# Two of seven row blocks of a weight slab's low half ahead of layer norm 1, and three slabs requested in two later steps

## The chip, the cores and the metric

The kernel runs on the eight cores of one Trainium2 chip, four cores on each of two dies. Each core has TensorE (PE: matmuls, with weight loads shown as PEld), VectorE (DVE), ScalarE (ACT), GpSimd (POOL) and SyncE (SP), which issues every DMA of this kernel; sixteen DMA engines per core carry them. The time of an execution is that of its slowest core, in microseconds (us).

## What is computed

One inference step of a decoder layer with 1024 channels: a prompt of 512 tokens and eight decoding samples of one token each. One input projection feeds two token mixers, a dilated sliding-window attention and an RWKV-7 recurrence with a matrix state per head; their outputs are concatenated and projected, then come a residual with layer norm 1, a gated convolutional feed-forward network of width 2816, and layer norm 2.

```python
def decoder_layer(x, ...):
    h, k_new, v_new, wkv_T = token_mixer(x, ..., w_in, ..., w_out)
    x1 = layer_norm(ALPHA * x + h, ln1_g, ln1_b)
    f, conv_T = conv_ffn(x1, conv_prev, w_ffn_in, conv_w, conv_b, w_ffn_out)
    y = layer_norm(ALPHA * x1 + f, ln2_g, ln2_b)

def conv_ffn(x, conv_prev, w_ffn_in, conv_w, conv_b, w_ffn_out):
    hu = x @ w_ffn_in
    gate_pre, up = hu[..., :D_FF], hu[..., D_FF:]
    c = depthwise_conv3(concat(conv_prev, gate_pre), conv_w) + conv_b
    return (silu(c) * up) @ w_ffn_out, ...
```

## The kernel before

Every core computes 64 prompt rows of the output, two halo rows and one sample (67 rows). Products are made in three parts: a float32 operand is split into a high half (a rounded copy, made by ScalarE) and a low half (original minus high, made by VectorE), and high x high, low x high and high x low are added in PSUM.

The program has one hand-written instruction list per engine. The stages in order of time: the input projection over 17 weight tiles; two waves of the RWKV recurrence, each with two blocks of 128 tokens, while the attention heads run between their steps; the output product over two slabs; layer norm 1; eleven slabs of the first FFN product; five of the second; layer norm 2.

In each wave a triangular matrix is inverted in six steps (numbered i = 0 to 11 over both waves, STEPS = 12). A step is a "halving" product (TensorE `banks<-xx,at`, in the last step of a wave `banks<-xx,off`), a "doubling" product (`banks<-xt,pc_...`, last `banks<-xt,pp`) and a transpose. Each halving product raises the semaphore `q_ps` twice, so `q_ps` reaches 22 at the end of step i = 10. ScalarE's copies of the transposes and its "diagonal" copies (line 997) raise `x_ready`, 14 per wave, so it is 28 when the diagonal copies of the second wave end. VectorE's `xt_ready` reaches 24 at the end of the inverse. Beside steps 9 and 10, `own_scores` (line 2138) raises `sc_ps` to 1 and 2.

The late weights are 18 slabs of 128 partitions x 4096 float32 (2 MB; the last one half of that): slabs 0 and 1 for the output product, 2 to 12 for the first FFN product (L_FF = 2), 13 to 17 for the second. A slab of the first FFN product has eight row blocks of 512 columns, of which seven are split (SPLIT_K = 7, 3584 columns) and one is used whole. Slab 0 lies alone (`first_float`), slabs 1 to 3 in a ring of three (`raw`), slabs 4 and 5 in `raw_late` and `raw_last`; slab l >= 5 is asked for when the product that uses slab l - 5 is done.

SyncE asks for slabs 0 to 3 together once the attention is done (line 676), slab 4 at the end of the inverse (line 680), then waits for the state and `y_ready` (line 683), and asks for `xo` (the rows of x for the residual), the two parameter rows of layer norm 1 broadcast to 80 partitions (`lnp`), `cstate` (the old rows of the convolution), two state outputs, and slabs 5 and on. All of these go through one DMA queue in the order of the program. `xo` and `cstate` each add 16 to `xo_landed`.

ScalarE makes the high halves: of slab 0 beside steps 10 and 11 (line 1047), of slabs 1, 2 and 3 from line 1078 on, of slab 4 behind the high halves of x1. VectorE makes the low halves of slab 0 behind the inverse and of slab 1 ahead of layer norm 1 (line 1623). At line 1651 it waits for `xo_landed` 32, and `norm(0, xo)` begins with z = ALPHA * xo + product, half by half, each behind its part of the output product (`out_half`, `slab_used`). After the norm come the low halves of x1, then those of slabs 2, 3 and 4 (line 1657), each whole. TensorE keeps itself busy during the norm with four products on constants (line 2296), transposes x1 (line 2300), and in `ff_product(0)` multiplies slab 2 in the order high x high, whole block, low x high, and, behind `slab_lo`, high x low (line 2325).

In SBUF the tiles `xo`, `z`, `x1`, `lnp`, ... lie over `kx`, `vx`, `kkx`, `bx`, which the recurrence reads until step 10.

Of the kernel before, what the change touches and what calls it, by code (L numbers as in the profile page):

```python
# [8 lines left out]
F32 = mybir.dt.float32  # L9
F32R = mybir.dt.float32r  # L10
ALU = mybir.AluOpType
# [5 lines left out]
D = 1024  # L17
# [4 lines left out]
AW = H * HD  # L22
# [10 lines left out]
NR = 80  # L33
# [6 lines left out]
NB = T // P  # L40
NLEV = 7
STEPS = NB // 2 * (NLEV - 1)
# [41 lines left out]
HIGH = 3  # L84
# [5 lines left out]
L_FF, L_DOWN = N_OUT, N_OUT + N_FF  # L90
N_LATE = N_OUT + N_FF + N_DOWN
RAW = 3
# [2 lines left out]
WARM_START, WARM_LN, WARM_CHAIN = 5, 4, 3  # L95
SPLIT_K = 7
LAST = N_LATE - 1


def shape_constants():  # L100
# [43 lines left out]
def layer(nc, a):  # L144
    perm = ExitStack()

    def sem(name):
        return perm.enter_context(nc.semaphore(name))

    def sb(stack, name, shape, dt=F32):  # L150
        return stack.enter_context(nc.sbuf_tensor(name, shape, dt))
# [126 lines left out]
            first_low = first_slab  # L278
    r2c = ExitStack()
    xo = sb(r2c, "xo", [NR, D])  # L280
    z = sb(r2c, "z", [NC, D])
    x1 = sb(r2c, "x1", [NC, D])
    lnp = sb(r2c, "lnp", [NR, 2, D])
    x1_hi = sb(r2c, "x1_hi", [P, KT, NC], F32R)
    x1_lo = sb(r2c, "x1_lo", [P, KT, NC], F32R)
    cstate = sb(r2c, "cstate", [P, FT, 2])
# [50 lines left out]
    def slab_place(l, first, ring, late, last):  # L337
        k = (l - 1) % RING
        return first[:, :] if l == 0 else ring[:, k, :] if k < RAW else (late, last)[k - RAW][:, :]

    def slab_raw(l):

        return slab_place(l, first_slab, raw, raw_late, raw_last)

    def slab_low_half(l):

        return slab_place(l, first_low, slab_lows, late_low, last_low)

    def slab_high_half(l):
        return s_hi[:, (l - 1) % HIGH, :] if l else first_high[:, :]  # L350

    def wait_landed(engine, l):
        k = (l - 1) % RING if l else RING
        engine.wait_ge(slab_landed[k], 16 * ((l - 1) // RING + 1) if l else 16)

    def split_size(l):

        return SPLIT_K * AW if L_FF <= l < L_DOWN else slab_size(l)

    def slab_size(l):  # L360
        return SLAB if l < N_LATE - 1 else SLAB * (FT - DOWN_K * (N_DOWN - 1)) // DOWN_K
# [84 lines left out]
    slab_lo = sem("slab_lo")  # L446
    slab_landed = [sem(f"slab_landed{k}") for k in range(RING + 1)]
    y_ready = sem("y_ready")
    xo_landed = sem("xo_landed")
    ln1_landed = sem("ln1_landed")  # L450
# [62 lines left out]
    x_ready = sem("x_ready")  # L513
# [39 lines left out]
    q_ps = sem("q_ps")  # L553
# [7 lines left out]
    sc_ps = sem("sc_ps")  # L561
# [40 lines left out]
    def _(sp):  # L602
# [7 lines left out]
        for q in range(4):  # L610
            x = slice(X_EDGES[q], X_EDGES[q + 1])
# [54 lines left out]
        def slab(l):  # L666
            n = slab_size(l)
            if l == RING:

                sp.wait_ge(slab_used, 1)  # L670
            if l > RING:

                sp.wait_ge(slab_used, l - RING + 1)
            sp.dma_start(slab_raw(l)[:, 0:n], a["late"][l, :, 0:n]).then_inc(slab_landed[(l - 1) % RING if l else RING], 16)

        for l in range(RAW + 1):
            slab(l)

        sp.wait_ge(xt_ready, 2 * STEPS)
        slab(RAW + 1)  # L680

        sp.wait_ge(state_ready, NB)
        sp.wait_ge(y_ready, 1)
        sp.dma_start(xo[:, :], a["xo"]).then_inc(xo_landed, 16)
        for k, n in enumerate(("ln1_g", "ln1_b")):
            sp.dma_start(lnp[:, k, :], a[n].broadcast_to([NR, D])).then_inc(ln1_landed, 16)
        sp.dma_start(cstate[:, :, :], a["cstate"]).then_inc(xo_landed, 16)
        for p in range(2):
            sp.dma_start(a["wkv_out"][rows(p)], s0[rows(p), :, rows(p)]).then_inc(outs, 16)
# [9 lines left out]
        for k in range(2):  # L699
            x = slice(AW * k, AW * k + AW)  # L700
# [48 lines left out]
    def _(ac):  # L749
# [319 lines left out]
        def slab_high(l):  # L1069
            n = split_size(l)  # L1070
            wait_landed(ac, l)
            if l > HIGH:
                ac.wait_ge(slab_used, l - HIGH + 1)
            ac.activation(slab_high_half(l)[:, 0:n], slab_raw(l)[:, 0:n], ACT.Copy).then_inc(slab_hi, 1)  # L1074
# [86 lines left out]
        slab_high(L_DOWN + HIGH + 1)  # L1161
        for l in range(L_DOWN + HIGH + 2, LAST):
            slab_high(l)
# [4 lines left out]
    def _(ve):  # L1168
# [9 lines left out]
        def tt(out, a0, a1, op):  # L1178
            return ve.tensor_tensor(out, a0, a1, op)  # L1179
# [11 lines left out]
        for q in range(4):  # L1191
            x = slice(2 * q, 2 * q + 2)
# [87 lines left out]
        for s in range(1, N_SLOT):  # L1280
# [39 lines left out]
            if s == 14:  # L1320
# [7 lines left out]
                for i, x in enumerate((sgw[:, :, XC - 1], kkx[:, :, XC - 1], bx[:, :, XC - 1], kown[:, :, OT], rfm[:, :, OT])):  # L1328
                    ins = ve.tensor_copy(scol[:, i, :], x)
# [184 lines left out]
        def chain_s(n):  # L1514

            flat = ktv[n // 2][:, n % 2, :].rearrange("p (c v) -> p c v", c=CC)
            ve.wait_ge(s_ps, n + 1)
            link(tt(flat, flat, banks[:, 6, :].rearrange("p (c v) -> p c v", c=CC), ALU.add))
            if n == NB - 1:

                ve.wait_ge(y_ps, 1)
            tt(s0[:, :, :], flat, dmask[:, :, :], ALU.mult).then_inc(state_ready, 1)
            own(state_ready)
# [81 lines left out]
        ve.tensor_copy(yy[:, :, OT:NC], scol[:, 6, :].unsqueeze(2)).then_inc(y_ready, 1)  # L1605
        own(y_ready)
        chain_s(NB - 1)
        def slab_low(l):
            n = split_size(l)
            ve.wait_ge(slab_hi, l + 2)  # L1610
            tt(slab_low_half(l)[:, 0:n], slab_raw(l)[:, 0:n], slab_high_half(l)[:, 0:n].bitcast(F32), ALU.subtract)\
                .then_inc(slab_lo, 1)

        ve.wait_ge(gn_sq, 1)
        link(tt(yy[:, :, :], gg[:, :, :], banks[:, 7, 0:CC * NC].rearrange("p (c t) -> p c t", c=CC), ALU.mult))
# [5 lines left out]
        own(mixb_ready)  # L1621
        tt(mix_lo[:, CC:KT, :], yy[:, :, :], mix_hi[:, CC:KT, :].bitcast(F32), ALU.subtract).then_inc(mixb_ready, 1)
        slab_low(1)

        def norm(i, res):

            out = (x1, z)[i]
            for k in range(2):
                x = slice(AW * k, AW * k + AW)
                if k:  # L1630
                    ve.wait_ge(slab_used, (N_OUT, N_LATE)[i])
                else:
                    ve.wait_ge(out_half, i + 1)
                ins = ve.scalar_tensor_tensor(z[:, x], res[0:NC, x], ALPHA, banks[0:NC, (5 - k, 2 + k)[i], :], ALU.mult, ALU.add,
                                              accum_out=lst[:, 5 * k:5 * k + 1])
            link(ins)

            ve.tensor_scalar(lst[:, 1:2], lst[:, 0:1], lst[:, 5:6], -1.0 / D, ALU.add, ALU.mult).then_inc(ln_cen, 1)
            own(ln_cen)
            ve.wait_ge((ln1_landed, ln2_landed)[i], 32)  # L1640
            centred = (out, x1)[i]
            link(stt(centred[:, :], z[:, :], lst[:, 1:2], lnp[0:NC, 0, :], ALU.add, ALU.mult))
            ve.wait_ge(ln_root, i + 1)
            link(ve.reciprocal(lst[:, 4:5], lst[:, 3:4]))
            for k in range(2):
                x = slice(AW * k, AW * k + AW)
                stt(out[:, x], centred[:, x], lst[:, 4:5], lnp[0:NC, 1, x], ALU.mult, ALU.add).then_inc(ln_done, 1)
            own(ln_done)
            own(ln_done)

        ve.wait_ge(xo_landed, 32)
        norm(0, xo)
        for k in range(2):
            ve.wait_ge(x1_split, (1, 3)[k])
            tt(x1_lo[:, 4 * k:4 * k + 4, :], banks[:, 4 + k, 0:4 * NC].rearrange("p (c t) -> p c t", c=4),
               x1_hi[:, 4 * k:4 * k + 4, :].bitcast(F32), ALU.subtract).then_inc(x1_low, 1)
        for l in range(L_FF, L_FF + HIGH):
            slab_low(l)

        def ff_conv(i):  # L1660
# [35 lines left out]
        for i in range(N_FF):  # L1696
            if i:
                ff_conv(i - 1)
            slab_low(L_FF + HIGH + i)
            if i >= 2:  # L1700
                ff_low(i - 2)
            if i:
                ff_gate(i - 1)
# [4 lines left out]
        slab_low(L_DOWN + HIGH + 1)  # L1708
        for l in range(L_DOWN + HIGH + 2, LAST):
            slab_low(l)  # L1710
# [3 lines left out]
    def _(pe):  # L1714
        def mm(out, l, r, start=True, stop=True):
            return pe.matmul(out, l, r, start=start, stop=stop)  # L1716
# [546 lines left out]
        def slab_ready(l):  # L2263
            pe.wait_ge(slab_hi, l + 2)
            pe.wait_ge(slab_lo, l + 2)
# [83 lines left out]
        for j in range(N_DOWN):  # L2349
            if j == 1:  # L2350
                ff_turn(N_FF - 1)
            l = L_DOWN + j
            if l < LAST:
                slab_ready(l)
            else:
                wait_landed(pe, LAST)
                pe.wait_ge(hh_ready, N_FF)
            n = min(DOWN_K, FT - DOWN_K * j)
            for m in range(2):
                for k in range(n):  # L2360
                    if l == LAST:
                        ins = mm(banks[0:NC, 2 + m, :], hh[:, k, :], slab_raw(l)[:, k * D + m * AW:k * D + (m + 1) * AW],
# [111 lines left out]
```

## Time and profile before

| what | us |
|---|---|
| time before, median of 3 runs | 401.08 (399.36 to 402.98) |
| the profiled execution | 402.7 |
| its span on the slowest core (core 2) | 400.9 |
| spans of the eight cores | 393.5 to 400.9 |
| TensorE busy on core 2 | 380.5 (95%) |
| VectorE busy on core 2 | 282.0 (70%) |
| ScalarE busy on core 2 | 213.1 (53%) |

The profile gives one execution. A row of the timeline holds the start and the length in us, the engine, the line, the operation, the tiles as out<-in, shapes, the number of merged instructions, and in brackets the idle time before the first of them with what ended it; "issue" there means that nothing the profile shows was waited for. A line can be that of a helper (L1716 is every matmul, L1179 every tensor-tensor operation of VectorE), so stages are told apart by tiles. The granted clock is the share of TensorE's full clock that it was given in a stretch: 1.00 is 2.4 GHz and 0.50 is 1.2 GHz.

### The profile page before, as it was taken

How to read it: one execution, taken by the hardware profiler on the slowest of the kernel's cores; microseconds unless marked ns; L12 is line 12 of the kernel's file. 1: busy time of each engine (PE TensorE's matmuls, PEld its weight loads, DVE VectorE, ACT ScalarE, POOL GpSimd, SP SyncE). 2: the span in 40 equal slices, each digit the busy share in tenths (PEclk: the TensorE clock that was granted, in tenths of full speed). 3: DMA queues.
4: the chain of work that ended last, by engine and by line, in shares of the span. 5: the costliest groups of instructions: out<-in, count | busy, mean ns of one | idle time of the engine just before them, and what ended most of it. 6: DMA issues, size and time to landing. Idle time of an engine off the chain costs nothing.

```text
span 400.9 us, 9168 instructions; the slowest of 8 cores (393.5 to 400.9 us)
## 1 busy us (share of the span) xinstructions
PE 380.5 (95%) x3917; PEld 302.0 (75%) x3917; DVE 282.0 (70%) x436; ACT 213.1 (53%) x305; POOL 20.8 (5%) x23
## 2 busy tenths in 40 slices
PE   7999999999999998899999999899988999999992
PEld 3899999999999886778688788798544555556550
DVE  1768963799775384687654767457889699989934
ACT  3576544464355354433425223527556999998801
POOL 0000000000000430100000010000200000000400
PEclk9999999999999999999999999859999999999997
DMA  7953143353020240101000019991967999999500
GB/s 219 321 239 106 56 157 109 125 200 100 23 90 2 73 121 15 30 15 30 15 2 2 16 25 350 335 320 61 285 213 251 323 333 348 339 330 337 220 2 27
DMA packets 11141, 61.82 MB, mean 154 GB/s; under 512 B 2774, under 2 KB 3186, under 8 KB 8156
## 3 DMA queue, kind: packets, MB, share of 16 engines
q1 hardware_dynamic: 11100, 61.23, 45.8%
q8 instruction: 31, 0.51, 0.5%
q14 instruction: 10, 0.08, 0.1%
HBM read 60.37 MB, written 0.85 MB: 153 GB/s over the span
## 4 chain that ended last, share of the span: by engine, by line
PE 82%; DVE 8%; ACT 5%; DMA 3%; issue 1%; SPq 1%; ACTq 0%; DVEq 0%
PE banks L1716 77%; DVE slab_lows L1179 3%; DMA w_raw<-in_w 3%; PE banks L1968 1%; ACT xx L994 1%; PE banks L2038 1%; PE banks L1929 1%; PE banks L2342 1%; ACT hu L1091 1%; DVE jtmp L1617 0%; DVE sscore L1376 0%; PE banks L1832 0%; SPq L612 0%; DVE off L1463 0%; DVE x L1182 0%
## 5 line engine op out<-in xcount | busy, mean ns | idle before, releaser
L1716 PE MATMUL banks<-x_hi,w_hi 128*128 128x258 f32 x272 | 76.5, 288 | 1.0 <-ACT x_hi L847 0.7
L1716 PE MATMUL banks<-x_lo,w_hi 128*128 128x258 f32 x272 | 76.5, 283 | 0.6 <-DVE x_lo L1179 0.6
L1716 PE MATMUL banks<-x_hi,w_lo 128*128 128x258 f32 x272 | 76.7, 284 | 0.0
L1716 PEld LDWEIGHTS banks<-x_hi,w_hi 128*128 128x128 f32 x272 | 50.6, 189 | 3.7 <-issue 2.3
L1716 PEld LDWEIGHTS banks<-x_lo,w_hi 128*128 128x128 f32 x272 | 51.4, 189 | 0.8 <-issue 0.7
L1716 PEld LDWEIGHTS banks<-x_hi,w_lo 128*128 128x128 f32 x272 | 51.3, 189 | 0.0
L1179 DVE TENSOR_TENSOR slab_lows<-raw,s_hi 128x3584 fp32r<-128x3584 f32 (+1 forms) x11 | 44.8, 4084 | 4.7 <-ACT s_hi L1074 4.3
L1074 ACT ACTIVATE s_hi<-raw 128x3584 fp32r<-128x3584 f32 (+1 forms) x11 | 36.8, 3357 | 2.1 <-DMA raw<-in_late 1.1
L1716 PE MATMUL banks<-s_hi,x_hi 128*67 128x512 f32 x77 | 32.9, 440 | 1.1 <-DVE slab_lows L1179 1.1
L756 ACT ACTIVATE w_hi<-w_raw 128x1024 fp32r<-128x1024 f32 x17 | 18.0, 1061 | 27.8 <-DMA w_raw<-in_w 27.7
L1716 PE MATMUL banks<-s_hi,x_lo 128*67 128x512 f32 x77 | 29.6, 397 | 0.0
L1179 DVE TENSOR_TENSOR w_lo<-w_raw,w_hi 128x1024 fp32r<-128x1024 f32 x17 | 20.7, 1225 | 9.7 <-ACT w_hi L756 9.3
L994 ACT ACTIVATE xx<-banks 128x256 f32<-128x256 f32 (+1 forms) x24 | 9.7, 403 | 19.4 <-PE banks L1968 18.7
L1716 PE MATMUL banks<-slab_lows,x_hi 128*67 128x512 f32 x49 | 18.3, 394 | 0.8 <-DVE slab_lows L1179 0.8
L1716 PEld LDWEIGHTS banks<-s_hi,x_hi 128*67 128x67 f32 x77 | 10.5, 137 | 10.7 <-issue 2.6
L776 ACT ACTIVATE pre<-banks 128x516 f32<-128x516 f32 x13 | 7.8, 603 | 18.8 <-PE banks L1716 18.7
L1716 PEld LDWEIGHTS banks<-s_hi,x_lo 128*67 128x67 f32 x77 | 10.6, 137 | 9.3 <-issue 3.2
L1716 PE MATMUL banks<-s_hi,h_hi 128*67 128x512 f32 x40 | 15.8, 396 | 0.0
L1716 PE MATMUL banks<-s_hi,h_lo 128*67 128x512 f32 x40 | 15.7, 393 | 0.0
L1716 PE MATMUL banks<-xx,at 64*64 64x64 f32 x640 | 12.1, 221 | 3.2 <-ACT xx L994 2.6
L1716 PEld LDWEIGHTS banks<-xx,at 64*64 64x64 f32 x640 | 10.5, 134 | 5.8 <-ACT xx L994 5.5
L1716 PEld LDWEIGHTS banks<-xt,pc_even 64*64 64x64 f32 x384 | 11.7, 135 | 3.6 <-issue 2.4
(356 smaller groups left out, 802.7 us busy)
## 6 DMA issues: line engine op xcount, KB each, us to landing
raw<-in_late SPq DMA_DIRECT2D x11, 2048.0 KB, 13.7
w_raw<-in_w SPq DMA_DIRECT2D x17, 512.0 KB, 3.3
raw_late<-in_late SPq DMA_DIRECT2D x3, 2048.0 KB, 12.3
raw_last<-in_late SPq DMA_DIRECT2D x3, 2048.0 KB, 13.0
own_raw<-in_w_qr SPq DMA_DIRECT2D x3, 1024.0 KB, 5.6
first_float<-in_late SPq DMA_DIRECT2D x1, 2048.0 KB, 8.7
abias<-in_abias SPq DMA_DIRECT2D x8, 132.0 KB
x_raw<-in_x SPq DMA_DIRECT2D x2, 512.0 KB, 8.6
```

What stands on the lines that cost most here:

```text
L756: ac.activation(w_hi[:, s % W_RING, :], w_raw[:, s % W_RING, :], ACT.Copy).then_inc(w_hi_ready, 1)
L776: ac.activation(halves(out), banks[:, b:b + 2, 0:XH], ACT.Copy).then_inc(in_copied, 1)
L994: ac.activation(out, made, ACT.Copy).then_inc(x_ready, 1)
L1074: ac.activation(slab_high_half(l)[:, 0:n], slab_raw(l)[:, 0:n], ACT.Copy).then_inc(slab_hi, 1)
L1091: ac.activation(zq[:, :], z[:, :], ACT.Square, bias=lst[:, 1:2], accum_out=lst[:, 2:3]).then_inc(sqrt_done, 1)
L1179: return ve.tensor_tensor(out, a0, a1, op)
L1716: return pe.matmul(out, l, r, start=start, stop=stop)
L1929: ins = pe.transpose(banks[:, tok_bank(n, i), quarter(c)], x[:, c, token(n)], ident)
L1968: ins = pe.transpose(banks[:, 2 * k + i // 2, (i % 2) * P:(i % 2) * P + P], xt[:, k, quarter(i)], ident)
L2038: ins = pe.transpose(banks[:, 5, n * OT:(n + 1) * OT], probs[:, h % 2, token(n)], ident[0:OT, 0:OT])
L2342: ins = pe.transpose(banks[:, 4 + i % 2, j * NC:(j + 1) * NC], hu[:, i % 2, quarter(j)], ident[0:NC, 0:NC])
```

## The change

On SyncE, slab 0 is still asked for once the attention is done. Slab 1 now waits for `q_ps` 22 (the halving product of step 10), slabs 2 and 3 for `x_ready` 28 (the diagonal copies of the second wave). Behind them, with a wait for `sc_ps` 2, come `xo` and the two rows of `lnp`; then, as before, slab 4 behind `xt_ready` 24, and behind the state and `y_ready` `cstate` and the rest. For the earlier landing `lnp` changes places with `z` and `x1` in SBUF. On VectorE the low half of slab 2 is made in two pieces: two row blocks (LOW_AHEAD = 2, 1024 columns) between slab 1's low half and layer norm 1, the other five (2560 columns) where the whole was; `slab_lo` rises with the second. Nothing else differs.

```diff
+LOW_AHEAD = 2
...
     xo = sb(r2c, "xo", [NR, D])
+    lnp = sb(r2c, "lnp", [NR, 2, D])
     z = sb(r2c, "z", [NC, D])
     x1 = sb(r2c, "x1", [NC, D])
-    lnp = sb(r2c, "lnp", [NR, 2, D])
...
-        for l in range(RAW + 1):
+        slab(0)
+
+        sp.wait_ge(q_ps, 2 * (STEPS - 1))
+        slab(1)
+        sp.wait_ge(x_ready, 14 * (NB // 2))
+        for l in range(2, RAW + 1):
             slab(l)
-
-        sp.wait_ge(xt_ready, 2 * STEPS)
-        slab(RAW + 1)
-
-        sp.wait_ge(state_ready, NB)
-        sp.wait_ge(y_ready, 1)
+        sp.wait_ge(sc_ps, 2)
         sp.dma_start(xo[:, :], a["xo"]).then_inc(xo_landed, 16)
         for k, n in enumerate(("ln1_g", "ln1_b")):
             sp.dma_start(lnp[:, k, :], a[n].broadcast_to([NR, D])).then_inc(ln1_landed, 16)
+
+        sp.wait_ge(xt_ready, 2 * STEPS)
+        slab(RAW + 1)
+
+        sp.wait_ge(state_ready, NB)
+        sp.wait_ge(y_ready, 1)
         sp.dma_start(cstate[:, :, :], a["cstate"]).then_inc(xo_landed, 16)
...
-        def slab_low(l):
-            n = split_size(l)
+        def slab_low(l, first=0, last=None):
+            x = slice(first, last or split_size(l))
             ve.wait_ge(slab_hi, l + 2)
-            tt(slab_low_half(l)[:, 0:n], slab_raw(l)[:, 0:n], slab_high_half(l)[:, 0:n].bitcast(F32), ALU.subtract)\
-                .then_inc(slab_lo, 1)
+            ins = tt(slab_low_half(l)[:, x], slab_raw(l)[:, x], slab_high_half(l)[:, x].bitcast(F32), ALU.subtract)
+            if last is None:
+                ins.then_inc(slab_lo, 1)
...
+        slab_low(L_FF, 0, LOW_AHEAD * AW)
         ve.wait_ge(xo_landed, 32)
         norm(0, xo)
...
-        for l in range(L_FF, L_FF + HIGH):
+        slab_low(L_FF, LOW_AHEAD * AW)
+        for l in range(L_FF + 1, L_FF + HIGH):
             slab_low(l)
```

## Rows read from the trace of the kernel before

**Rows 1.** The view of the cores: span and mean granted clock of four cores.

```profile
core 2: 400.9 us, clock 0.978
core 3: 396.7 us, clock 0.992
core 4: 398.8 us, clock 0.982
core 6: 396.7 us, clock 0.994
```

**Rows 2.** The timeline of TensorE, one row each of core 2, core 3, core 4.

```profile
256.11 0.33 PE L1716 MATMUL banks<-xx,off 64*64 64x64 f32 x3 [1.47 <-issue]
...
251.39 0.33 PE L1716 MATMUL banks<-xx,at 64*64 64x64 f32 x3 [1.84 <-issue]
...
251.12 0.42 PE L1716 MATMUL banks<-xx,at 64*64 64x64 f32 x3 [1.73 <-issue]
```

**Rows 3.** The same view of core 6: the inverse, the transposes, the first FFN products.

```profile
250.73 0.33 PE L1716 MATMUL banks<-xx,at 64*64 64x64 f32 x3 [0.89 <-issue]
...
258.40 0.33 PE L1716 MATMUL banks<-xx,off 64*64 64x64 f32 x3 [1.17 <-issue]
...
289.05 0.47 PE L2300 MATMUL banks<-cst,x 67*128 67x67 f32 x4 [0.24 <-DVE x L1182]
...
295.24 1.83 PE L1716 MATMUL banks<-slab_lows,x_hi 128*67 128x512 f32 x7 [0.81 <-DVE slab_lows L1179]
...
299.05 0.44 PE L1716 MATMUL banks<-s_hi,x_hi 128*67 128x512 f32 x1 [1.12 <-DVE slab_lows L1179]
```

**Rows 4.** Windows of core 2: engines busy, granted clock, DMA share, GB/s.

```profile
260.00:265.00 5.00, 5.00 (x35) 4.88 (x33) 3.45 (x3) 0.00 (x0) 0.00 (x0) 0.50 1.09 341
```

**Rows 5.** The timeline of SyncE: core 2, one row, then core 6, two rows.

```profile
239.33 0.35 SPq L674 DMA_DIRECT2D first_float<-in_late  x1
...
241.33 0.35 SPq L674 DMA_DIRECT2D first_float<-in_late  x1
...
275.70 0.43 SPq L687 DMA_DIRECT2D cstate<-in_cstate  x1
```

**Rows 6.** The page, section 3: the DMA queue of kind instruction (core 2).

```profile
q8 instruction: 31, 0.51, 0.5%
```

**Rows 7.** Windows as in rows 4: four of core 6, then one of core 5.

```profile
241.30:243.50 2.20, 2.10 (x73) 1.81 (x72) 1.74 (x4) 1.16 (x3) 0.00 (x0) 1.00 0.00 0
...
242.20:250.00 7.80, 7.45 (x223) 6.75 (x222) 5.20 (x11) 1.72 (x5) 0.00 (x0) 1.00 0.84 279
...
250.00:274.40 24.40, 22.42 (x300) 20.52 (x299) 17.65 (x27) 14.59 (x17) 0.00 (x0) 1.00 0.99 334
...
275.40:279.60 4.20, 4.20 (x20) 2.51 (x19) 4.06 (x6) 4.20 (x2) 0.00 (x0) 1.00 0.95 234
...
243.00:247.00 4.00, 3.90 (x86) 3.60 (x86) 2.49 (x6) 0.52 (x2) 0.00 (x0) 1.00 1.03 414
```

**Rows 8.** The timeline of ScalarE on core 6.

```profile
256.58 2.57 ACT L1002 ACTIVATE xf<-xt 64x512 f32<-64x512 f32 x4
...
269.21 3.62 ACT L1074 ACTIVATE s_hi<-raw 128x4096 fp32r<-128x4096 f32 x1
...
275.29 6.29 ACT L1074 ACTIVATE s_hi<-raw 128x3584 fp32r<-128x3584 f32 x2
```

**Rows 9.** DMA issues of core 6, 240 to 276: count, size, us to landing.

```profile
cstate<-in_cstate SPq DMA_DIRECT2D x1, 22.0 KB, 5.6
```

**Rows 10.** The timeline of VectorE on core 6, around layer norm 1.

```profile
278.85 4.42 DVE L1179 TENSOR_TENSOR slab_lows<-raw,s_hi 128x4096 fp32r<-128x4096 f32 x1
...
284.56 0.68 DVE L1634 SCALAR_TENSOR_TENSOR z<-xo,banks 67x512 f32<-67x512 f32 x1 [1.29 <-PE banks L1716]
...
291.31 7.68 DVE L1179 TENSOR_TENSOR slab_lows<-raw,s_hi 128x3584 fp32r<-128x3584 f32 x2
```

**Rows 11.** The page, section 5: VectorE's low halves of 1024 columns.

```profile
L1179 DVE TENSOR_TENSOR w_lo<-w_raw,w_hi 128x1024 fp32r<-128x1024 f32 x17 | 20.7, 1225 | 9.7 <-ACT w_hi L756 9.3
```

More of the change, by code:

```diff
@@ L674, in slab @@
             sp.dma_start(slab_raw(l)[:, 0:n], a["late"][l, :, 0:n]).then_inc(slab_landed[(l - 1) % RING if l else RING], 16)
-        for l in range(RAW + 1):
+        slab(0)
[3 more added lines that the diff above has]
+        for l in range(2, RAW + 1):
             slab(l)
+        sp.wait_ge(sc_ps, 2)
+        sp.dma_start(xo[:, :], a["xo"]).then_inc(xo_landed, 16)
+        for k, n in enumerate(("ln1_g", "ln1_b")):
+            sp.dma_start(lnp[:, k, :], a[n].broadcast_to([NR, D])).then_inc(ln1_landed, 16)
         sp.wait_ge(xt_ready, 2 * STEPS)
@@ L683, in _ @@
         sp.wait_ge(y_ready, 1)
-        sp.dma_start(xo[:, :], a["xo"]).then_inc(xo_landed, 16)
-        for k, n in enumerate(("ln1_g", "ln1_b")):
-            sp.dma_start(lnp[:, k, :], a[n].broadcast_to([NR, D])).then_inc(ln1_landed, 16)
         sp.dma_start(cstate[:, :, :], a["cstate"]).then_inc(xo_landed, 16)
```

## The prediction

> **What bounds the kernel now.** I read the view of the cores first: all eight run the same program, and the slowest sets the time. The profiled execution took 402.7 us, of which core 2's span is 400.9; 1.8 us lie outside the span. The median of the runs is 401.08, so this execution is 1.6 us slower than a typical one. The spans fall into two kinds [rows 1]: cores 2 and 4 have the lowest mean clock (0.978, 0.982) and the longest spans, core 6 has 0.994 and 396.7.
>
> Next, the timeline of TensorE around 248 to 260 us shows where the clock went. On core 2 TensorE stands idle for 1.47 us three matmuls before the end of the last halving step and waits for nothing that the profile names ("issue"); core 4 has 1.73 us and core 3 1.84 us, three matmuls before the end of the step before [rows 2]. Core 6 has a gap at each of the two places, 0.89 and 1.17 us [rows 3]. On core 2 the granted clock then stands at 0.50, the 1.2 GHz level [rows 4]; core 3's single gap was followed by no fall there. Slab 0 was asked for 2.0 us earlier on core 2 than on core 6 [rows 5], yet core 2 ends 4.2 us later, so its fall cost about 6.2 us beyond what core 6's own gaps cost. Core 4 ends 2.1 us behind core 6.
>
> Why "issue"? A DMA queue of kind "instruction" moves 31 packets, 0.51 MB [rows 6]. The page counts 3917 matmuls and as many weight loads: 7834 instructions over 31 packets is about 253 in each. At the short matmuls of the inverse, such a packet lasts TensorE only some 7 us. The gaps lie in the stretch in which SyncE has 8 MB of slabs queued (slabs 0 to 3, which the program asks for together, on core 6 from 241.33 on [rows 5]), with the 16 DMA engines busy all the time [rows 7]. I read them as instruction packets that stand behind slab data.
>
> So the end is set by TensorE's chain: the inverse with its gaps, the output product, layer norm 1, and then eleven slabs of the FFN at TensorE's pace. What is won or lost before the FFN moves the end one to one.
>
> **The change part by part.** I cost it on core 6, the latest core that kept its clock, in the profiled execution's time.
>
> *Slab 1 behind the last but one halving product (q_ps 22), slabs 2 and 3 behind x_ready 28.* The first gap (0.89) comes while slab 0 moves, and slab 0 is asked for as before; what goes is the traffic of slabs 1 to 3 on other cores. It can stay whole or go: 0 to 0.89; nothing separates the two ends, so I take half, 0.45. The second gap (1.17) comes while slab 1 or 2 moves. In the new order slab 1 is asked for only when TensorE is past the first of the two places, where its next packet of instructions is asked for, and first data came 2.2 us after such a request on this core (slab 0: request 241.33, nothing moved until 243.50 [rows 5, 7]). I take the packet to be ahead: 1.17 gone. Bounds: 0, if slab 1 still gets ahead, and 1.17.
>
> The engine's rule for queues speaks to the first gap. The Trainium skill, DMA: Bandwidth & Descriptors, section Queues, rings and completion order, says that a DMA engine alternates between queues only at packet boundaries, a packet being several descriptors. By that rule the first gap would stay at 0.89, and the sum would be 0.44 us longer. No run here separates it yet.
>
> Are the slabs still there in time? A slab has 2.097 MB and streams at 334 GB/s on core 6 [rows 7], 6.3 us; with 2.2 us ahead and 1.7 us of landing that is 10.2 us. Slab 1, asked for near 251, lands near 261, and its conversion on ScalarE starts at 269.21. x_ready reaches 28 when the diagonal copies end, at 256.58 + 2.57 = 259.15. Slab 2 then lands at 269.4 and is converted from 275.29; slab 3 lands at 275.7 and is converted from about 278.4 [rows 8]. These delays are hidden; the smallest margin is some 2.7 us, and that much later they would show. Slab 4 is converted behind the transposes of layer norm 1 (289.05 [rows 3]).
>
> *xo and the layer norm rows ahead of slab 4; cstate stays behind it.* This is the part that costs. norm(0) on VectorE starts with a wait for xo_landed 32, which is xo and cstate together. Now xo, both parameter rows and cstate all come behind slab 4, on an empty queue, and cstate lands 5.6 us after its request at 275.70, at 281.3 [rows 5, 9]; layer norm 1 starts at 284.56 [rows 10], so 3.3 us are spare. In the new order all of SyncE's DMAs from slab 2 on stand in front of cstate in one queue, and they start only at 259.15: first data 2.2; slabs 2, 3 and 4, 6.29 MB at 334 GB/s, 18.8; xo and the two rows, 0.98 MB at the 234 GB/s of the stretch in which they moved, 4.2 [rows 7]; landing 1.7 (from the end of that stretch, 279.6, to 281.3). Sum: 259.15 + 26.9 = 286.05. Without the second gap layer norm 1 would want to start at 284.56 - 1.17 = 283.39. So it waits 2.7 us; its second operation waited 0.1 of its own, so 2.6 reach the path. Queued behind that wait on VectorE stand the whole norm, the low halves of x1 and of slabs 2 to 4; TensorE waits for the norm with its transposes. Bounds: at the 414 GB/s that core 5 moved from 243 to 247 the three slabs take 15.2 us, cstate lands at 282.4, and nothing is lost; at the 279 GB/s of core 6's first 7.8 us [rows 7] they take 22.5, and the wait is 6.4. I take 2.6, by the rate of the longest stretch.
>
> *Two of seven blocks of slab 2's low half ahead of the norm.* 1024 columns cost 1.23 us (the same operation on a weight tile [rows 11]). VectorE stands idle 1.29 us before the norm, between slab 1's low half and its first operation [rows 10]: hidden with 0.06 to spare, and if that cover goes, the norm is later by what sticks out; under the wait for cstate there is room for all of it. Behind the norm the other 2560 columns cost, on the line between 1024 (1.23) and 3584 (7.68 / 2 = 3.84 [rows 10]), 2.8, so slab 2's low half ends 1.0 earlier and so does slab 3's. TensorE waits for these two, 0.81 and 1.12 us [rows 3]; both waits can give, and the gain is 1.0. Its bounds are 0 (if the norm's delay comes from the piece itself) and 1.2.
>
> **Sum on core 6:** 396.7 - 0.45 - 1.17 - 1.0 + 2.6 = 396.7. With 1.8 outside the span: 398.5. Core 2, without its fall and with the same terms, ends earlier than core 6, as its request came 2.0 us earlier; so core 6's kind becomes the slowest. Against the median of 401.08 that is 0.6% less, against the profiled execution 1.0%; I don't scale the sum to the median, because what sets this execution apart is the fall on core 2, and that core no longer counts.
>
> **The rivals.**
> - *Forecast: the gaps of the inverse and the fall of the clock go, and the wait moves to cstate.* 398.5; with cstate between 0.7 and 2.7 us late, 396.6 to 398.6. For it: one queue, served in order (xo's group, asked for behind slab 4, was landed only after it). Chance 0.37.
> - *cstate is in time*, since eight cores that pause between slabs leave each other more bandwidth (414 GB/s): 396.7 - 0.45 - 1.17 - 1.0 + 1.8 = 395.9. Against it: from 250 on the rate held at 334 for 24 us. Chance 0.2.
> - *The other side: the clock falls at layer norm 1.* Place: before the transposes TensorE was idle 0.24 us [rows 3]; with the norm 2.6 later that is 2.8, longer than the gaps of 1.47 and 1.73 after which cores 2 and 4 fell to 1.2 GHz. It decides where the idleness there passes the 1.47 us after which core 2 fell. Price: between 2.1 us (core 4 against core 6) and 6.2 (core 2): 400.6 to 404.7, middle 402.6, slower than before. Against it: core 3 kept its clock after 1.84, and dense products of the FFN follow at once. Chance 0.28.
> - *The change doesn't do what it says*, because the idle time marked "issue" is not due to the slabs. The Trainium skill, Runtime: NRT & Kernel Launch, section Instruction fetch mechanics, says that instructions arrive in blocks of 256 by the sequencer's own DMA queue, and that crossing a block is mostly hidden. By that rule gaps and falls stay. The 253 instructions per packet agree with its block; the gaps don't agree with "hidden". As a mechanism of this kernel: core 2 keeps its 400.9, gains 1.0 from the low half, and pays what part of the cstate wait its later norm leaves, 0 to 2.6: 399.9 to 402.5, with 1.8 outside 401.7 to 404.3. Chance 0.1.
> - The rest, 0.05: slab 1 gets ahead of the instruction packet and the second gap grows.
>
> **How the numbers follow.** The predicted time is the forecast's, 398.5 us. The range runs from 395.3, just under "cstate in time" (lower still if the first gap goes whole), to the middle of the fall at layer norm 1, 402.6; what is left out is the upper part of that case and the rest, under 0.2. A measurement of this kernel can tell about 1% from no change, 397.1 to 405.1. Faster than that: "in time" with 0.2 and the lower part of the forecast with 0.1, 0.30. Slower: the top of the fall and of the rest, 0.07. Within 1%: 0.63.
>
> **What would show it.** Timeline of TensorE: no "issue" gap at the last halving step, a smaller one at the step before, and no granted clock of 0.50 near 260. The view of DMA issues: cstate landing near 286 on a core like 6. VectorE: the norm's first operation idle before it, released by DMA cstate rather than by TensorE, and a 1024-column piece ahead of it; behind it 2560 columns. TensorE's waits for slab 2's and 3's low halves, together 1.93 us before, about 0.9. It is wrong if cstate lands before 283.4, if a core falls to 1.2 GHz at the transposes, or if the second gap stays.

## The result and the profile after

The changed kernel takes 402.72 us (median of 22 runs, 401.42 to 427.94); the kernel before took 403.57 beside it. Both medians hold some runs disturbed by a second, slower state, so the comparison is made between the undisturbed ones: ratio 1.0056, 95% interval 1.0034 to 1.0078. The change costs 0.6%. 398.5 had been forecast, with a range up to 402.6.

The profiled execution took 403.7 us, 401.9 of it the span of core 3. This view answers to [rows 1]:

```profile
core 0: 395.1 us, clock 0.991
core 1: 398.0 us, clock 0.986
core 2: 392.7 us, clock 0.996
core 3: 401.9 us, clock 0.984
core 4: 398.9 us, clock 0.985
core 5: 393.4 us, clock 0.993
core 6: 399.2 us, clock 0.982
core 7: 392.9 us, clock 0.994
```

Cores 2, 5 and 7 end earlier than any core did before (393.5 at best), while core 3 is 5.2 us later than its own 396.7 of before. What parts them is in VectorE's timeline at the start of layer norm 1. Ahead of `z` stand the two merged low-half pieces (slab 1's 4096 columns and the new 1024), behind the norm the 2560 and 3584 columns of slabs 2 and 3; these rows answer to [rows 10]:

```profile
core 2 of [0, 1, 2, 3, 4, 5, 6, 7], span 392.7 us
...
281.80 0.68 DVE L1642 SCALAR_TENSOR_TENSOR z<-xo,banks 67x512 f32<-67x512 f32 x1 [0.98 <-DMA cstate<-in_cstate]
...
core 6 of [0, 1, 2, 3, 4, 5, 6, 7], span 399.2 us
...
276.72 5.56 DVE L1186 TENSOR_TENSOR slab_lows<-raw,s_hi 128x4096 fp32r<-128x4096 f32 x2
287.34 0.68 DVE L1642 SCALAR_TENSOR_TENSOR z<-xo,banks 67x512 f32<-67x512 f32 x1 [5.06 <-DMA cstate<-in_cstate]
...
294.09 6.62 DVE L1186 TENSOR_TENSOR slab_lows<-raw,s_hi 128x2560 fp32r<-128x2560 f32 x2
...
core 3 of [0, 1, 2, 3, 4, 5, 6, 7], span 401.9 us
...
290.25 0.68 DVE L1642 SCALAR_TENSOR_TENSOR z<-xo,banks 67x512 f32<-67x512 f32 x1 [5.56 <-DMA cstate<-in_cstate]
```

Before, `z` waited 1.29 to 1.31 us for TensorE on all eight cores. Now it waits for `cstate` on all eight, 0.52 us (core 7) to 5.56 us (core 3). The chain that ended last on core 3, in shares of its span, says the same (4% is some 16 us, from the issue of `cstate` to its landing):

```profile
PE banks L1726 73%; DMA cstate<-in_cstate 4%; DMA low_up<-in_low_up 3%; PE banks L1978 1%; DMA w_raw<-in_w 1%; ACT xx L1001 1%; PE banks L2048 1%; PE banks L1939 1%; PE banks L2352 1%; ACT hu L1098 1%; DVE w_lo L1186 1%; SPq L613 1%; DVE own_lo L1186 1%; ACT w_hi L763 1%; DVE z L1642 1%
```

SyncE's timeline on core 6, and its DMA issue of `cstate` (last column: us from issue to landing), show why; they answer to [rows 5, 9]:

```profile
258.47 0.80 SPq L675 DMA_DIRECT2D raw<-in_late  x2
259.31 2.15 SPq L685 DMA_DIRECT2D xo<-in_xo  x1
261.50 0.51 SPq L687 DMA_DIRECT2D lnp<-in_ln_g  x1
262.06 0.48 SPq L687 DMA_DIRECT2D lnp<-in_ln_b  x1
262.60 0.45 SPq L675 DMA_DIRECT2D raw_late<-in_late  x1
272.25 0.35 SPq L694 DMA_DIRECT2D cstate<-in_cstate  x1
```

```profile
cstate<-in_cstate SPq DMA_DIRECT2D x1, 22.0 KB, 15.1
```

`cstate` is asked for 3.5 us earlier than before (272.25 against 275.70) and lands 6 us later (287.3 against 281.3): 15.1 us under way instead of 5.6, for 22 KB. It stands behind slabs 2 and 3, 1 MB of `xo` and parameter rows, and slab 4, all of which are now requested from 258 us on.

TensorE's timeline: on core 3 the gap at step 10's halving product is still there, then half the clock for 3.4 us, no gap at the last halving step (`off`), and a long wait for the norm. Core 6 lists no gap, but its 64 products of step 10 take 1.61 us. Core 2 shows the stretch behind the norm without a late `cstate`.

```profile
core 3 of [0, 1, 2, 3, 4, 5, 6, 7], span 401.9 us
...
250.94 0.33 PE L1726 MATMUL banks<-xx,at 64*64 64x64 f32 x3 [1.74 <-issue]
...
252.24 3.58 PE L1726 MATMUL banks<-xt,pc_even 64*64 64x64 f32 x64
...
257.83 1.18 PE L1726 MATMUL banks<-xx,off 64*64 64x64 f32 x32
...
294.50 1.37 PE L2310 MATMUL banks<-cst,x 67*128 67x67 f32 x8 [5.38 <-DVE x L1189]
...
core 6 of [0, 1, 2, 3, 4, 5, 6, 7], span 399.2 us
...
248.57 1.61 PE L1726 MATMUL banks<-xx,at 64*64 64x64 f32 x64
...
core 2 of [0, 1, 2, 3, 4, 5, 6, 7], span 392.7 us
...
286.05 0.46 PE L2310 MATMUL banks<-cst,x 67*128 67x67 f32 x4 [0.79 <-DVE x L1189]
...
291.28 1.76 PE L1726 MATMUL banks<-slab_lows,x_hi 128*67 128x512 f32 x7
...
294.98 0.44 PE L1726 MATMUL banks<-s_hi,x_hi 128*67 128x512 f32 x1 [1.07 <-DVE slab_lows L1186]
```

The last halving step runs in one piece on all eight cores: the second gap is gone. The first gap stands on six cores, 0.31 to 1.74 us: on cores 0, 3, 4 and 7, which had it before (0.34 to 1.84), and on cores 1 and 2, which had none. Core 5 has none before or after. On core 6 the products of step 10 took 2.37 us from first to last before (from 248.69 to 251.06) and take 1.61 now, against 1.16 on core 5, where nothing holds them; so this gap shrank and did not go altogether. Of TensorE's two waits for low halves behind the norm (0.81 and 1.12 in [rows 3]) the first is gone and the second remains at 1.07. The windows view (length, busy time of PE, PEld, DVE, ACT, POOL, granted clock, DMA share, GB/s) shows the clock of core 3 behind its first gap and at layer norm 1:

```profile
core 3: us, PE busy (x) PEld busy (x) DVE busy (x) ACT busy (x) POOL busy (x), PEclk, DMA share, GB/s
252.40:255.80 3.40, 3.40 (x65) 3.28 (x63) 1.15 (x3) 1.31 (x2) 0.00 (x0) 0.50 0.72 222
290.00:293.30 3.30, 0.00 (x0) 0.00 (x0) 2.79 (x6) 1.44 (x3) 0.23 (x1) 1.00 1.03 353
293.40:300.10 6.70, 5.60 (x18) 3.17 (x18) 5.46 (x7) 4.10 (x4) 0.00 (x0) 0.50 0.87 366
```

Six cores (0, 1, 3, 4, 5, 6) were granted 0.50 in the stretch behind their wait for `cstate`; cores 2 and 7, which waited least, were not.

A useful measure is the time from the start of `z` to the end of a core. Before, it was 112.0 to 112.3 us on every core; after, 110.8 to 112.5. So a core's end is its start of `z` plus nearly a constant, and nearly all that differs between cores (`z` at 281.8 on core 2, at 290.25 on core 3) has happened by then.

### The profile page after: what moved, and what is told of

It is laid out like the page before. It is cut to its first block, busy times and chain, and to the rows that moved or that the text cites. A ratio compares the mean times of both kernels' runs of the same rounds, so it can differ in the third digit from the quotient of the medians.

```text
span 401.9 us, 9169 instructions; the slowest of 8 cores (392.7 to 401.9 us)
## 1 busy us (share of the span) xinstructions
PE 376.7 (94%) x3917; PEld 298.7 (74%) x3917; DVE 278.7 (69%) x437; ACT 213.4 (53%) x305; POOL 18.4 (5%) x23
## 4 chain that ended last, share of the span: by engine, by line
PE 77%; DMA 8%; ACT 6%; DVE 5%; issue 1%; SPq 1%; ACTq 0%; DVEq 0%
PE banks L1726 73%; DMA cstate<-in_cstate 4%; DMA low_up<-in_low_up 3%; PE banks L1978 1%; DMA w_raw<-in_w 1%; ACT xx L1001 1%; PE banks L2048 1%; PE banks L1939 1%; PE banks L2352 1%; ACT hu L1098 1%; DVE w_lo L1186 1%; SPq L613 1%; DVE own_lo L1186 1%; ACT w_hi L763 1%; DVE z L1642 1%
## 5 line engine op out<-in xcount | busy, mean ns | idle before, releaser
L1186 DVE TENSOR_TENSOR slab_lows<-raw,s_hi 128x3584 fp32r<-128x3584 f32 (+3 forms) x12 | 44.9, 3755 | 5.0 <-ACT s_hi L1081 4.7
L1726 PE MATMUL banks<-s_hi,x_hi 128*67 128x512 f32 x77 | 34.7, 466 | 0.0
L1726 PEld LDWEIGHTS banks<-xt,pc_even 64*64 64x64 f32 x384 | 13.1, 148 | 3.4 <-issue 2.4
## 6 DMA issues: line engine op xcount, KB each, us to landing
first_float<-in_late SPq DMA_DIRECT2D x1, 2048.0 KB, 10.9
```

## The experiments

Theory A: the loss is the wait for `cstate` at `z`, with a fall of the clock behind it. Theory B: it lies in the stretched requests themselves. Ratios are to the kernel before.

**cstate ahead of slab 4.**

```diff
         for k, n in enumerate(("ln1_g", "ln1_b")):
             sp.dma_start(lnp[:, k, :], a[n].broadcast_to([NR, D])).then_inc(ln1_landed, 16)
+        sp.dma_start(cstate[:, :, :], a["cstate"]).then_inc(xo_landed, 16)
...
         sp.wait_ge(y_ready, 1)
-        sp.dma_start(cstate[:, :, :], a["cstate"]).then_inc(xo_landed, 16)
```

> The changed kernel with one transfer moved: cstate is asked for right behind xo and the layer-norm parameters, ahead of slab 4, instead of behind it. Theory A (cstate, queued behind the 2 MB of slab 4, holds back the z step by 0.5 to 5.6 us, and TensorE, idle for that long, is then given half its clock): the wait for cstate at z goes on all cores, no core falls to 0.5 between 288 and 300 us, and the slowest core ends where cores 2 and 7 of the changed kernel did, which hardly waited (392.7, 392.9), a little later for the spread: span 393 to 397, 5 to 8 us under the changed kernel, ratio to the kernel before 0.985 to 0.992. Theory B (the loss lies in the stretched requests themselves: the first gap that stayed, slabs 2 and 3 that come later and a feed-forward part that waits for its slabs): the time stays at 401 to 403, ratio 1.002 to 1.008, the wait at z merely moves to a slab.

Measured: 397.69 us, ratio 0.9942 (0.9910 to 0.9974), spans 391.8 to 396.3. The wait is gone on seven cores (0.94 us remain on core 2), and no core falls to 0.50 at layer norm 1. The slowest span lies in theory A's 393 to 397, the ratio is just above its 0.985 to 0.992, and theory B's 401 to 403 is excluded. This version beats both kernels.

**z without cstate.** The transfer stays behind slab 4; only what waits for it changes.

```diff
-        sp.dma_start(cstate[:, :, :], a["cstate"]).then_inc(xo_landed, 16)
+        sp.dma_start(cstate[:, :, :], a["cstate"]).then_inc(att_left, 16)
...
-        pool.wait_ge(xo_landed, 32)
+        pool.wait_ge(att_left, 80)
...
-        ve.wait_ge(xo_landed, 32)
+        ve.wait_ge(xo_landed, 16)
         norm(0, xo)
```

> The changed kernel with cstate left where it is in the queue, but counted on another semaphore, so that z waits for xo alone and only GpSimd, which lays cstate down for the convolution, waits for cstate. Theory A: the same gain as with cstate asked for early, within 1 us, because it is the wait and not the place of the transfer that costs; span 393 to 397, ratio 0.985 to 0.992. Theory B: 401 to 403, ratio 1.002 to 1.008. If the early place of cstate helps in another way (slab 5 and what follows it on the queue leaves sooner) the two runs differ by over 1 us.

Measured: 398.21 us, ratio 0.9949 (0.9915 to 0.9983), no wait for a DMA at `z` on any core; what is left there is 0.15 to 0.18 us for TensorE. The ratio is again just above the 0.985 to 0.992 expected. The time is that of the run above: the wait costs, not the place of the 22 KB in the queue.

**Each half of the change alone.** First the low split with all requests as before; then the requests without the split.

```diff
+        slab_low(L_FF, 0, LOW_AHEAD * AW)
         ve.wait_ge(xo_landed, 32)
...
-        for l in range(L_FF, L_FF + HIGH):
+        slab_low(L_FF, LOW_AHEAD * AW)
+        for l in range(L_FF + 1, L_FF + HIGH):
             slab_low(l)
```

```diff
-        for l in range(RAW + 1):
+        slab(0)
+
+        sp.wait_ge(q_ps, 2 * (STEPS - 1))
+        slab(1)
+        sp.wait_ge(x_ready, 14 * (NB // 2))
+        for l in range(2, RAW + 1):
             slab(l)
+        sp.wait_ge(sc_ps, 2)
+        sp.dma_start(xo[:, :], a["xo"]).then_inc(xo_landed, 16)
...
```

> The kernel before with only the low part of slab 0 split (two of seven row blocks ahead of layer norm 1); all requests as before. If the 1.06 us that VectorE has less to do after layer norm 1 lies on the path: 1.0 us under the kernel before, ratio 0.997 to 0.998. If TensorE's own work or the clock sets the end there: ratio 0.999 to 1.001. If the 1.2 us in front of z delay the norm: ratio 1.001 to 1.004.

> The changed kernel without the split of the low part: only the requests are changed. Theory A: the wait for cstate and the clock fall at layer norm 1 are as in the changed kernel, and VectorE has 1.06 us more after the norm: 0.5 to 1.2 us above the changed kernel, ratio to the kernel before 1.006 to 1.010. If the split is what harms (1.23 us of VectorE ahead of z): 1 to 3 us below the changed kernel, ratio 0.997 to 1.003.

What is split is slab 2, the first of the FFN; the expectation's "slab 0" is a slip. Measured: the split alone 398.84 us, ratio 0.9961 (0.9927 to 0.9995); from `z` to the end 111.0 to 111.1 us on all cores, against 112.0 to 112.3 before: a gain of 1.1. The requests alone 402.19 us, ratio 1.0038 (1.0003 to 1.0073), with waits for `cstate` of 1.44 to 6.01 us:

```profile
288.00 0.68 DVE L1642 SCALAR_TENSOR_TENSOR z<-xo,banks 67x512 f32<-67x512 f32 x1 [6.01 <-DMA cstate<-in_cstate]
...
281.14 0.68 DVE L1642 SCALAR_TENSOR_TENSOR z<-xo,banks 67x512 f32<-67x512 f32 x1 [1.44 <-DMA cstate<-in_cstate]
```

These are cores 1 and 3. The loss is in SyncE's half. I had expected this run above the changed kernel's 1.0056, and the intervals cannot tell the two apart: where the slowest core waits for `cstate` and then runs at half its clock, the time from `z` to its end is 111.9 without the split (core 2) and 111.65 with it (core 3 of the changed kernel), so the split's gain hardly shows there.

**Products on constants through the wait.**

```diff
-WARM_START, WARM_LN, WARM_CHAIN = 5, 4, 3
+WARM_START, WARM_LN, WARM_CHAIN = 5, 9, 3
```

> The changed kernel with nine in place of four products on constants on TensorE between the output product and layer norm 1's transposes: five more of 0.90 us, 4.5 us. Theory A in two parts: the wait for cstate costs its own length, and the clock that falls behind it 1.7 to 3.4 us more. Then the wait at z stays on every core (0.5 to 5.6 us), no core falls to 0.5 at layer norm 1, cores with a wait of 4 us or more end 1.7 to 3.4 us earlier than in the changed kernel, cores that hardly wait end 3 to 4 us later (the products come on top), and the slowest is at 396 to 399 in its span: ratio to the kernel before 0.994 to 1.001. If the clock falls for another reason than the idle TensorE: falls stay, ratio 1.005 or more.

Measured: 401.56 us, ratio 1.0043 (1.0018 to 1.0068): a miss. On core 0, `z`, TensorE's products and the window of the wait:

```profile
287.68 0.68 DVE L1642 SCALAR_TENSOR_TENSOR z<-xo,banks 67x512 f32<-67x512 f32 x1 [5.23 <-DMA cstate<-in_cstate]
```

```profile
283.25 7.89 PE L1726 MATMUL banks<-cst 128*128 128x512 f32 x18
291.92 0.46 PE L2310 MATMUL banks<-cst,x 67*128 67x67 f32 x4 [0.78 <-DVE x L1189]
```

```profile
282.00:290.00 8.00, 8.00 (x23) 3.80 (x22) 2.70 (x7) 0.74 (x1) 0.23 (x1) 1.00 0.97 316
290.00:296.00 6.00, 5.02 (x23) 2.42 (x22) 4.71 (x7) 4.01 (x7) 0.00 (x0) 1.00 0.97 363
```

No core fell at layer norm 1, as expected, and the four that waited 4.56 to 5.23 us then took 110.7 to 110.9 us from `z` to the end. With the fall, cores of the changed kernel took 111.1 to 112.5. So the fall cost 0.2 to 1.8 us, not the 1.7 to 3.4 I had put down, and the time did not come back: the wait itself is the loss. The cores that hardly waited paid for the extra products (113.5 to 114.3).

**Is the staging of slabs 1 to 3 worth anything?** Slabs 0 to 3 together, the rest as in the run with `cstate` ahead.

```diff
-        slab(0)
-        sp.wait_ge(q_ps, 2 * (STEPS - 1))
-        slab(1)
-        sp.wait_ge(x_ready, 14 * (NB // 2))
-        for l in range(2, RAW + 1):
+        for l in range(RAW + 1):
             slab(l)
```

> Slabs 0 to 3 asked for together as in the kernel before; the low part split; xo, the layer-norm rows and cstate all ahead of slab 4. Against the run with cstate ahead this takes away the staging of slabs 1 to 3 alone. If the staging is worth its gap: the idle 0.9 to 1.8 us at one of the last two halving steps, and a fall of the clock on some cores, are back, and the time is that of the split alone, ratio to the kernel before 0.995 to 0.998, 1 to 2 us above the run with cstate ahead. If the staging brings nothing in the end: ratio 0.993 to 0.995.

Measured: 398.45 us, ratio 0.9973 (0.9943 to 1.0002). Three kernels were then timed again on one chip:

> The changed kernel once more, on the same chip as the next two, so that the three can be compared with each other. Ratio to the kernel before 1.003 to 1.008.

> The kernel with cstate ahead once more. If the wait for cstate is all that the change loses, 4 to 5 us under the changed kernel: ratio to the kernel before 0.991 to 0.997.

> Slabs 0 to 3 asked for together, the low part split, xo, the layer-norm rows and cstate ahead of slab 4, once more. If staging slabs 1 to 3 is worth its second gap (1.17 us in the forecast): 1 to 1.5 us above the run with cstate ahead, ratio 0.995 to 0.999; if it brings nothing that reaches the end: the same ratio as that run within 0.001.

| kernel, one chip | median us | ratio (95%) | start of z, eight cores |
|---|---|---|---|
| changed | 401.54 | 1.0020 (0.9989 to 1.0051) | 281.0 to 289.4 |
| cstate ahead | 396.53 | 0.9919 (0.9891 to 0.9947) | 280.7 to 282.8 |
| group ahead, not staged | 398.65 | 0.9963 (0.9941 to 0.9985) | 280.5 to 287.1 |

Beside these runs the changed kernel's loss is smaller than 1.0056 and its interval reaches below 1; the 5.0 us between it and the run with `cstate` ahead are clear. Staging is worth 2.1 us by the medians, at intervals that just touch; the traces support it. In the staged run beside it (`cstate` ahead) six cores have a first gap of 0.34 to 0.85 us, and none has a second. In the unstaged run five of eight cores have a gap of 0.41 to 2.02 us at step 10, four have one of 0.62 to 1.17 at the last halving step, and cores 4 and 7 fall to half their clock behind gaps of 2.02 and 1.97. These are core 4's row and core 1's two:

```profile
251.63 0.33 PE L1721 MATMUL banks<-xx,at 64*64 64x64 f32 x3 [2.02 <-issue]
...
250.21 0.33 PE L1721 MATMUL banks<-xx,at 64*64 64x64 f32 x3 [1.15 <-issue]
...
257.88 0.33 PE L1721 MATMUL banks<-xx,off 64*64 64x64 f32 x3 [1.17 <-issue]
```

**What holds the first gap?** Three ways to cut the slabs' transfers, all with `cstate` ahead of slab 4 and with the counts waited for raised to match; the first has slab 0 in four, the second slabs 0 to 3 each in four and not staged, the third one quarter of slab 0 early and the rest with slab 1.

```diff
-            sp.dma_start(slab_raw(l)[:, 0:n], a["late"][l, :, 0:n]).then_inc(slab_landed[(l - 1) % RING if l else RING], 16)
+            for q in range(4 if l <= 0 else 1):
+                x = slice(n // 4 * q, n // 4 * (q + 1)) if l <= 0 else slice(0, n)
+                sp.dma_start(slab_raw(l)[:, x], a["late"][l, :, x]).then_inc(slab_landed[(l - 1) % RING if l else RING], 16)
```

In the second run the two zeros are threes. The third:

```diff
-        slab(0)
+        sp.dma_start(slab_raw(0)[:, 0:SLAB // 4], a["late"][0, :, 0:SLAB // 4]).then_inc(slab_landed[RING], 16)

         sp.wait_ge(q_ps, 2 * (STEPS - 1))
+        sp.dma_start(slab_raw(0)[:, SLAB // 4:SLAB], a["late"][0, :, SLAB // 4:SLAB]).then_inc(att_left, 16)
         slab(1)
```

> The run with cstate ahead, with slab 0 asked for as four transfers of 0.5 MB one behind the other at the same point instead of one of 2 MB. If the first gap is a packet of instructions that waits until the slab's part on its DMA engine has ended (6.2 us for a whole slab), it can now go in between parts, after 1.5 us or so: the idle 0.3 to 2.25 us at the halving step before the last falls below 0.5 on every core, no core falls to 0.5 near 251 us, and the time is 0.5 to 1.5 us below the run with cstate ahead, ratio to the kernel before 0.990 to 0.993. If the gap has another cause, or the packet waits until the whole queue is empty: gaps as they were, ratio 0.994.

> Slabs 0 to 3 all asked for at once as in the kernel before, but each as four transfers of 0.5 MB; low part split, and xo, the layer-norm rows and cstate ahead of slab 4. If it is the size of the pieces on one DMA engine that holds back the packets of instructions, both gaps of the inverse fall below 0.5 us with no staging at all: ratio 0.990 to 0.994. If it is the amount that is queued: gaps of 0.9 to 1.8 us as in the kernel before, ratio 0.995 to 0.999.

> The run with cstate ahead, with only the first quarter of slab 0 (0.5 MB) asked for at the old point and the other three quarters with slab 1, behind the halving product of step 10; ScalarE converts the first quarter at step 10 and the rest behind the inverse, so the output product starts later and the whole time says nothing. Looked at is the first gap, at step 10. Theory: it is a packet of instructions held back by slab 0's data, so with a quarter of the data, gone by about 244 us, the idle time there falls below 0.3 us on all cores (0.34 to 2.25 us on seven of eight cores with the whole slab), and 3.5 MB asked for at about 248 us bring a gap back at the last halving step. Rival (the gap belongs to the program at this place, data or not, or to what was queued before it): 0.3 to 2 us as before.

Measured: slab 0 in four, 397.86 us, ratio 0.9965 (0.9931 to 0.9998), first gaps of 0.33 to 1.45 us on six cores: a miss. All four slabs in four, 399.87 us, ratio 0.9984 (0.9950 to 1.0017), gaps of 0.35 to 1.77 on all eight cores: a miss. One quarter early: 408.0 us, which says nothing by itself; no core has an "issue" gap from 225 to 275 us. Core 1 of this run, step 10's halving product and the windows around it:

```profile
248.35 1.16 PE L1728 MATMUL banks<-xx,at 64*64 64x64 f32 x64
```

```profile
240.00:244.00 4.00, 3.90 (x98) 3.41 (x98) 2.82 (x5) 1.16 (x3) 0.00 (x0) 1.00 0.40 131
244.00:248.00 4.00, 4.00 (x86) 3.86 (x84) 2.20 (x5) 0.09 (x1) 0.00 (x0) 1.00 0.01 4
```

and core 1 of the run with `cstate` ahead, timed again, in the same places:

```profile
249.22 0.33 PE L1726 MATMUL banks<-xx,at 64*64 64x64 f32 x3 [0.85 <-issue]
```

```profile
244.00:248.00 4.00, 3.90 (x108) 3.60 (x108) 2.48 (x5) 0.77 (x2) 0.00 (x0) 1.00 0.59 246
```

With 4 GB/s moving ahead of the product there is no gap; with slab 0 moving at 246 there is one. So slab 0's data makes the first gap.

That it does so by holding back instructions is in the DMA records of the kept traces. The queue of kind instruction moves packets of 16 KB, and one of them ends shortly before each gap does. On core 3 of the changed kernel it falls into the stretch from 248.5 to 249.6 us (packets, MB, share of the 16 engines):

```profile
q8 instruction: 1, 0.02, 5.2%
```

Its record runs from 248.55 to 249.47, and TensorE goes on at 250.94. On all six cores with a first gap TensorE goes on 1.44 to 1.60 us behind the end of this packet (on core 0, with the smallest gap, the packet ends at 247.14 and TensorE goes on at 248.74). With a quarter of slab 0 the packet has ended by 244.3 to 245.9 on the eight cores, with the whole slab by 246.9 to 249.5. So the prediction's reading of "issue" is borne out.

The half of my expectation that wanted the second gap back was wrong. The rest of slab 0 was asked for at 249.57 on core 1 and 35 GB/s moved there from 248 to 252, but 213 to 238 moved on cores 0, 3, 5 and 7, and none of them has a second gap. The next instruction packet had ended by 252.8 at the latest, over 2 us before the last halving step began on its core: slab data ahead of a product cost nothing here once the packet was in.

Cutting the transfer, with nothing left between the pieces, does not help. Why not stays open. The Trainium skill, DMA: Bandwidth & Descriptors, section Queues, rings and completion order, says that a DMA engine drains a whole packet, "≈9-17 descriptors typical, spec ceiling ≤64", from one ring before it moves on. Near the upper figure four queued pieces could count as one; no run here shows where the boundary lies.

## Why the prediction was wrong

Two sums, core by core, against the kernel before, in us:

| | forecast, core 6 | core 6 | core 3 (slowest) |
|---|---|---|---|
| z could start (VectorE idle, without cstate) | -1.2 to -1.6 | -2.3 (284.56 to 282.28) | 0.0 (284.68 to 284.69) |
| wait for cstate | +2.6 | +5.06 | +5.56 |
| z to the end | -1.0 | -0.3 (112.14 to 111.86) | -0.4 (112.02 to 111.65) |
| span | 396.7 | 399.2 | 401.9 |

- *The gaps of the inverse*: the *second gap* is gone on all cores; on core 6 the last halving step takes 1.18 us instead of 2.62, 1.44 less, where 1.17 had been put down. The *first gap* gave 0.76 on core 6, where half of it, 0.45, had been taken, but six other cores have it. The mean of "stays" and "goes" described no core: the gap comes with slab 0's data, which is asked for as before, and not with slabs 1 to 3. The Trainium skill's rule of packets, which the prediction weighed against its mean (DMA: Bandwidth & Descriptors, section Queues, rings and completion order), lets the first gap stay, and that is what most cores show.
- *The wait for cstate*: the mechanism was right, place and queue included, and this term of the sum was mis-sized: 2.6 was forecast, 5.06 measured on core 6 and 5.56 on core 3, inside the bounds of 0 to 6.4. (TensorE's product would have held `z` for some 0.16 of it anyway, as in the run where `z` does not wait for `cstate`.) From the request of slabs 2 and 3 the forecast had 26.9 us to the landing of `cstate` and 24.2 to the point where `z` was ready; core 6 took 28.9 (258.47 to 287.34) and 23.8 (to 282.28). On all eight cores `z` was ready 23.8 us after that request, since both follow from the same chain, while the landing took 24.3 to 29.4. The mean of the eight landings, 26.8, is what the forecast had; but the time is set by the core with the longest one. On core 6 the rate was lower than the forecast's 334 GB/s for the slabs, which it had taken from one stretch:

```profile
261.00:268.00 7.00, 7.00 (x80) 6.63 (x80) 6.69 (x6) 4.22 (x6) 0.00 (x0) 1.00 1.00 337
268.00:275.00 7.00, 6.96 (x53) 5.16 (x52) 4.79 (x7) 5.42 (x4) 0.00 (x0) 1.00 0.94 284
275.00:282.00 7.00, 6.62 (x30) 3.71 (x29) 6.86 (x7) 4.56 (x2) 0.00 (x0) 1.00 1.08 270
```

- *Which core is slowest*: "core 6's kind" failed. Core 3 kept a first gap of 1.74, then ran 3.4 us at half clock, so its `z` was ready no sooner than before, and its requests, tied to products of that same inverse, went out last, slabs 2 and 3 at 260.90. That alone does not lengthen the wait, as `z` is late by as much; but core 3's landing also took the longest, 29.4 us. The four cores that asked by 257.81 took 24.3 to 26.8, the four that asked from 258.47 on 27.4 to 29.4. When the changed kernel was timed again, the core that asked last (core 4, at 260.36) had the longest landing too, 29.0. No run shows why.
- *The low half's split*: forecast 1.0, measured 1.1 where nothing else interferes (the split alone), 0.3 to 0.4 on cores 6 and 3.
- *The other side, the clock falls at layer norm 1*, had 0.28 and its place was right on six cores. Its price, 2.1 to 6.2 taken from falls inside the inverse, was not: 0.2 to 1.8. Its time, 400.6 to 404.7, contains the result, but that is luck: most of it came through the longer wait. That the wait and the fall come together was seen; that the wait alone could carry the loss lay in the bounds of its step (up to 6.4 us), but was no rival with a chance of its own. The case against it called core 3's gap before a single one; that core had a second, 0.62, and kept its clock all the same.
- *"cstate is in time"* held for no core; *the change doesn't do what it says* fell: the gaps are the slabs' doing.
- *The sum itself* took 0.45 for the first gap beside a wait that had been worked out with only the second gap gone. An earlier `z` only waits longer for `cstate`: with its own landing at 286.05 the sum is 397.1, and the forecast 398.9 instead of 398.5. That is too little to change the outcome.

Between the forecast's span of 396.7 and the measured 401.9 stand two steps: 2.5 us too little for the wait on core 6, and a slowest core another 2.7 us behind that one. The other errors on core 6, 0.7 more gained ahead of `z` and 0.7 less behind it, cancel by luck.

## What to carry to other kernels

When big transfers are moved behind triggers, follow the smallest transfer behind them in the same queue and ask what its semaphore shares: here 22 KB that the norm does not read held the norm for up to 5.6 us, and moving one line ahead of a slab, or counting it apart, turned a loss of 0.2 to 0.6% (the smaller figure is not clear of noise) into a gain of 0.5 to 0.8%. Work such a wait out for the core whose transfers take longest, here the ones that ask last, and not for a typical one. Price a fall of the clock by what else would wait in that stretch, not by a fall elsewhere.

## What the runs showed of the hardware

- A fall to 1.2 GHz behind layer norm 1 cost 0.2 to 1.8 us in up to 6.8 us at half speed, and part of it fell where TensorE would have waited for low halves anyway (1.07 us on core 2, no such wait on core 6); in the run of the requests alone, cores with and without a fall both took about 112.0 us from `z` to the end (111.9 to 112.2, one at 113.0).
- In the profiled execution of the changed kernel the cores that asked later were served more slowly. Slab 0, 2 MB on an empty queue, landed 8.9 to 9.5 us after the request on the four cores that asked by 239.96 us, with the first data after 0.95 to 0.98; on the four that asked from 240.69 to 241.21 it took 10.1 to 10.9, with the first data after 2.35 to 2.48. The Trainium skill, HBM Reference, section Specifications (TRN2), says that two cores share one domain's 716 GB/s. No row shows which cores share a domain, so that sharing is the cause is not shown.
- TensorE's gaps marked "issue" end 1.44 to 1.60 us behind a 16 KB packet of its instruction queue. They vanish when no slab data moves ahead of that packet, and did not vanish when a 2 MB transfer was cut into four back to back.
